# Conditioning columns 128 wide, and a reordered start, in a two-layer hybrid block

### What is the reference?

```python
h = x
cond = jax.nn.silu(c)
for l in range(DEPTH):                       # DEPTH = 2
    ada = (cond @ w_ada[l] + b_ada[l]).reshape(bsz, 9, 1024)
    u = modulate(h, norm_pre[l, 0], ada[:, 0], ada[:, 1])   # rmsnorm(h) * gain * (1 + scale) + shift
    y = swiglu(u, ffn1_w_up[l], ffn1_w_down[l])             # 1024 -> 2 x 2816 -> 1024
    h = h + 0.5 * ada[:, 2][:, None, :] * rmsnorm(y, norm_post[l, 0])
    ...
```

### Which lines change?

The columns of the conditioning are made 128 times side by side: the product's moving operand is the vector repeated (`to_broadcast([P, P])`), or all of `ones`, and VectorE reads one of the 128. The ten row loads of the first layer are issued by SyncE between the loads of x and by ScalarE ahead of everything; those of the second layer, and the one-hot table, come from ScalarE after the first weights are split, and are turned and placed separately. SyncE issues the first weights right behind two conditioning blocks. Silu comes ahead of the roots. The first two chunks are split in two halves each, and the products of slices 0 to 3 wait for the first half alone. The products of slice 4 go ahead of the last sum, and the split of the third chunk's low part ahead of the last gains. A loop of filler products is added with a count of zero.

```diff
+FILLERS = 0
+ROWS_BY_SYNC = {1: (8, 9), 2: (6, 7), 3: ()}
+ROWS_BY_ACT = (0, 1, 2, 3, 4, 5)
 FIRST_ORDER = [("k", half, k) for half in range(2) for k in range(2)] + \
-    [("columns", 5), ("sum", 1), ("line",), ("columns", 6), ("k", 0, 2), ("k", 1, 2), ("sum", 2), ("k", 0, 3), ("k", 1, 3),
-     ("columns", 7), ("sum", 3)] + [("k", half, k) for k in range(4, KT) for half in range(2)]
+    [("columns", 5), ("rows", 1), ("sum", 1), ("line",), ("columns", 6), ("k", 0, 2), ("k", 1, 2), ("sum", 2), ("k", 0, 3), ("k", 1, 3),
+     ("columns", 7), ("k", 0, 4), ("k", 1, 4), ("sum", 3)] + [("k", half, k) for k in range(5, KT) for half in range(2)]
...
# SyncE
             for t in range(TB):
                 sp.dma_start(h[:, t, :], x.rearrange("a (c t) d -> c (a t) d", t=TB)[:, t, :]).then_inc(x_loaded[t], 16)
+                if t:
+                    for n in ROWS_BY_SYNC[t]:
+                        load_row(sp, 0, n)
             load_first_ada(0)
             load_first_ada(4)
-            for l in range(DEPTH):
-                load_rows(l)
             load_first_weights(0)
             load_first_weights(1)
...
# TensorE
                         if kind == "line":
                             pe.wait_ge(line_loaded, 32)
+                            pe.wait_ge(const_ready, 4)
+                            pe.wait_ge(rows_placed, DEPTH)
...
                         if k == 0:
+                            pe.wait_ge(front_lo, half + 1)
+                        if k == KT // 2:
                             pe.wait_ge(lo_split[s].sem, lo_split[s].of(L, (c0 + half) // 2 + 1))
...
-                place = 16 + 2 * (n // 4) + t
-                return bank[COLUMN_BANK[n % 4]][:, place:place + 1]
+                place = 2 * (n // 4) + t
+                return bank[COLUMN_BANK[n % 4]][:, place * P:(place + 1) * P]
...
-                        m = pe.matmul(column(n, t), first_ada_w[n][:, k, t * P:(t + 1) * P], cond[:, k:k + 1], start=k == 0, stop=k == KT - 1)
+                        m = pe.matmul(column(n, t), first_ada_w[n][:, k, t * P:(t + 1) * P], cond[:, k:k + 1].to_broadcast([P, P]),
+                                      start=k == 0, stop=k == KT - 1)
...
-                    m = pe.matmul(column(n, t), first_ada_acc[i][:, t * P:(t + 1) * P], ones[:, 0:1], start=True, stop=True)
+                    m = pe.matmul(column(n, t), first_ada_acc[i][:, t * P:(t + 1) * P], ones[:, :], start=True, stop=True)
...
+            def turn_rows(l):
+                pe.wait_ge(rows_loaded, 16 * 10 * (l + 1))
+                b = bank[6 + l]
+                pe.transpose(b[:, 0:72], rows_a[l][:, :], ident[0:72, 0:72])
+                pe.transpose(b[:, 72:V_LOADED], rows_b[l][:, :], ident[0:V_LOADED - 72, 0:V_LOADED - 72]).then_inc(rows_turned, 1)
+
             for t in range(TB):
+                if t == 2:
+                    turn_rows(0)
...
+            for _ in range(FILLERS):
+                pe.matmul(bank[3][:, 0:P], ident[:, :], ident[:, :], start=True, stop=True)
...
# ScalarE
+            def front_high(half):
+                act.wait_ge(raw_loaded[half].sem, 16)
+                act.activation(w_hi[half][:, 0:CHUNK_ELEMS // 2], raw[half][:, 0:CHUNK_ELEMS // 2], ACT.Copy).then_inc(front_hi, 1)
+
+            def rest_high(half):
+                act.activation(w_hi[half][:, CHUNK_ELEMS // 2:], raw[half][:, CHUNK_ELEMS // 2:], ACT.Copy).then_inc(hi_split[half].sem, 1)
+
+            for n in ROWS_BY_ACT:
+                load_row(act, 0, n)
+            act.wait_ge(c_turned, 1)
+            act.activation(cond[:, :], bank[7][:, 0:KT], ACT.Silu).then_inc(cond_ready, 1)
+            act.wait_ge(pool_start, 4)
             load_root_table()
-            act.dma_start(onehot[:, :], bucket_onehot).then_inc(line_loaded, 16)
-            act.dma_start(rel33[0:NUM_BUCKETS, :], rel_bias).then_inc(line_loaded, 16)
             for t in range(TB):
                 h_rooted(0, t)
-            act.wait_ge(c_turned, 1)
-            act.activation(cond[:, :], bank[7][:, 0:KT], ACT.Silu).then_inc(cond_ready, 1)
...
-            split(0, 0, 1)
+            front_high(0)
             first_high((0, 1))
-            split(0, 1, 1)
+            front_high(1)
+            rest_high(0)
+            rest_high(1)
+            for n in range(10):
+                load_row(act, 1, n)
+            act.dma_start(onehot[:, :], bucket_onehot).then_inc(line_loaded, 16)
+            act.dma_start(rel33[0:NUM_BUCKETS, :], rel_bias).then_inc(line_loaded, 16)
...
# VectorE
+            v.wait_ge(cond_ready, 1)
             for t in range(TB):
+                if t == TB - 1:
+                    first_sum(0, 0, 2)
                 invert_h(0, t)
                 first_scaled(t)
-            v.wait_ge(cond_ready, 1)
-            first_sum(0)
-            place_vectors()
+            first_sum(0, 2)
+            place_vectors(0)
             v.wait_ge(rows_placed, 1)
             first_gains(0)
             first_mod(0)
             first_mod(1)
-            split(0, 0, 1)
+            front_low(0)
             first_low(0)
             first_low(1)
-            split(0, 1, 1)
+            front_low(1)
             first_sum(1)
+            rest_low(0)
+            rest_low(1)
+            place_vectors(1)
             first_gains(1)
```

More of the change, by code:

```diff
@@ L354, in build @@
         const_ready, c_turned, ident_ready = sem("const_ready"), sem("c_turned"), sem("ident_ready")
+        front_hi, front_lo = sem("front_hi"), sem("front_lo")
         rows_loaded, rows_turned, rows_placed, spread_loaded, vec_steps = sem("rows_loaded"), sem("rows_turned"), sem("rows_placed"), sem("spread_loaded"), sem("vec_steps")
@@ L478, in ada_before, with load_row, rb @@
             return ada_index(L, f, j, s) + 1 - len(ada_slots(L, f))
+        def load_row(engine, l, n):
+            def rb(a, b):
+                return rows_b[l][a - 72:b - 72, :]
+            dst, src = ((rows_a[l][:, :], b_ada[l].rearrange("(k p) -> k p", p=P)),
+                        (rb(V_PRE, V_POST), norm_pre[l].rearrange("a (k p) -> (a k) p", p=P)),
+                        (rb(V_POST, V_GNORM), norm_post[l].rearrange("a (k p) -> (a k) p", p=P)),
+                        (rb(V_GNORM, V_DNORM), gla_norm[l].rearrange("(k p) -> k p", p=P)),
+                        (rb(V_DNORM, V_SD), diff_norm[l].rearrange("(k p) -> k p", p=P)),
+                        (rb(V_SD, V_BGLU), s5_d[l].rearrange("(k g) n -> k (g n)", k=4)),
+                        (rb(V_BGLU, V_BALPHA), s5_b_glu[l].rearrange("(k p) -> k p", p=P)),
+                        (rb(V_BALPHA, V_LRE), gla_b_alpha[l].rearrange("(k p) -> k p", p=P)),
+                        (rb(V_LRE, V_LIM), s5_lam_re[l].rearrange("(j g) p -> j (g p)", g=2)),
+                        (rb(V_LIM, V_LSTEP), s5_lam_im[l].rearrange("(j g) p -> j (g p)", g=2)))[n]
+            engine.dma_start(dst, src).then_inc(rows_loaded, 16)
         block = ctx.enter_context(nc.Block())
@@ L744, in first_up @@
                             continue
+                        if kind == "rows":
+                            turn_rows(what[0])
+                            continue
                         if kind == "line":
                             pe.wait_ge(line_loaded, 32)
+                            pe.wait_ge(const_ready, 4)
+                            pe.wait_ge(rows_placed, DEPTH)
                             pe.matmul(bank[7][0:N_MAPS, :], rel33[:, :], onehot[:, 0:SEQ], start=True, stop=True).then_inc(line_made, 1)
@@ L1265, in _ @@
             first_columns(4)
[L1266 to L1272, removed]
+            pe.wait_ge(pool_start, 4)
             summed_columns(0)
             pe.wait_ge(hat_by_act, KT)
+            for _ in range(FILLERS):
+                pe.matmul(bank[3][:, 0:P], ident[:, :], ident[:, :], start=True, stop=True)
             for L in range(DEPTH):
@@ L1644, in _ @@
             st = Steps(act, scalar_steps)
-            act.wait_ge(const_ready, 4)
+            def front_high(half):
[8 more added lines that the diff above has]
+            act.wait_ge(pool_start, 4)
             load_root_table()
-            act.dma_start(onehot[:, :], bucket_onehot).then_inc(line_loaded, 16)
-            act.dma_start(rel33[0:NUM_BUCKETS, :], rel_bias).then_inc(line_loaded, 16)
             for t in range(TB):
                 h_rooted(0, t)
-            act.wait_ge(c_turned, 1)
-            act.activation(cond[:, :], bank[7][:, 0:KT], ACT.Silu).then_inc(cond_ready, 1)
             for half in range(2):
@@ L2037, in _, with place_vectors @@
             R = [pscr[:, i] for i in range(12)]
[L2039 to L2043, removed]
+            def place_vectors(l):
+                v.wait_ge(rows_turned, l + 1)
+                v.tensor_copy(vec_all[:, l, 0:V_LOADED], bank[6 + l][:, 0:V_LOADED]).then_inc(rows_placed, 1)
             def place_steps():
@@ L2442, in first_gains @@
                 v.wait_ge(first_column, 2 * n + 2)
```

(22 more changed lines are left out.)

### What does the profiler show before the change?

One profiled execution on the slowest core, in us unless ns is written; L12 is line 12 of the kernel. 1 busy time (PEld: TensorE's weight loads), 2 busy tenths in 40 slices (PEclk: granted clock), 3 DMA queues, 4 the chain that ended last, 5 costly groups with the idle time before them and its releaser, 6 DMA issues. The chain is left out here.

```text
span 2584.8 us, 32227 instructions
## 1 busy us (share of the span) xinstructions
PE 2556.8 (99%) x12657; PEld 2139.1 (83%) x12657; DVE 1391.3 (54%) x2136; ACT 976.5 (38%) x1251; POOL 77.3 (3%) x61
## 2 busy tenths in 40 slices
PE   7999999999999999999999999999999999999999
PEld 6888888988877888888888888899878778888887
DVE  5788336754355568532268862386452646653323
ACT  3222225644246552222252222356442654522212
POOL 0000001300000000000000000041000000000000
PEclk7999999999999999999999999999999999999999
DMA  7775232223242237322337742232221423333222
GB/s 242 244 231 191 98 114 78 82 74 99 66 98 66 82 101 246 126 97 98 130 120 237 229 140 97 90 94 82 85 87 58 106 66 114 99 130 97 94 88 79
DMA packets 260548, 307.16 MB, mean 119 GB/s; under 512 B 18087, under 2 KB 233515, under 8 KB 260436
## 3 DMA queue, kind: packets, MB, share of 16 engines
q1 hardware_dynamic: 259904, 304.85, 36.8%
q10 hardware_dynamic: 532, 0.73, 0.1%
HBM read 303.44 MB, written 2.45 MB: 118 GB/s over the span
## 5 line engine op out<-in xcount | busy, mean ns | idle before, releaser
L647 PE MATMUL psum<-u_hi,w_both_hi 128*128 128x512 f32 (+1 forms) x2064 | 796.9, 386 | 4.8 <-DVE u_lo L1845 4.8
L649 PE MATMUL psum<-u_hi,w_both_lo 128*128 128x512 f32 (+1 forms) x2064 | 786.7, 381 | 0.0
L648 PE MATMUL psum<-u_lo,w_both_hi 128*128 128x512 f32 (+1 forms) x2064 | 785.9, 381 | 0.0
L1818 DVE TENSOR_TENSOR w_both_lo<-raw,w_both_hi 128x2048 fp32r<-128x2048 f32 x182 | 418.6, 2300 | 497.7 <-ACT w_both_hi L1292 496.8
L1292 ACT ACTIVATE w_both_hi<-raw 128x2048 fp32r<-128x2048 f32 (+1 forms) x182 | 346.2, 1902 | 610.8 <-PE psum L649 606.6
L647 PEld LDWEIGHTS psum<-u_hi,w_both_hi 128*128 128x128 f32 x2064 | 390.3, 189 | 84.9 <-issue 13.3
L649 PEld LDWEIGHTS psum<-u_hi,w_both_lo 128*128 128x128 f32 x2064 | 389.9, 189 | 75.0
L648 PEld LDWEIGHTS psum<-u_lo,w_both_hi 128*128 128x128 f32 x2064 | 390.5, 189 | 70.9
L1811 DVE SCALAR_TENSOR_TENSOR ada_acc<-ada_w,cond,ada_acc 128x256 f32<-128x256 f32 x448 | 217.2, 485 | 16.0
L647 PE MATMUL psum<-w_both_hi,g_hi 128*128 128x512 f32 x576 | 224.1, 389 | 0.0
L648 PE MATMUL psum<-w_both_lo,g_hi 128*128 128x512 f32 x576 | 224.1, 389 | 0.0
(11 more groups left out here) (371 smaller groups left out, 3252.0 us busy)
## 6 DMA issues: line engine op xcount, KB each, us to landing
raw<-in_ffn_w_up SPq DMA_DIRECT2D x88, 1024.0 KB, 5.1
ada_w<-in_w_ada SPq DMA_DIRECT2D x64, 1024.0 KB, 5.1
raw<-in_w_in SPq DMA_DIRECT2D x52, 1024.0 KB, 5.2
raw<-in_ffn_w_down SPq DMA_DIRECT2D x44, 1024.0 KB, 4.9
raw<-in_w_branch SPq DMA_DIRECT2D x12, 1024.0 KB, 5.1
first_ada_w<-in_w_ada SPq DMA_DIRECT2D x8, 1024.0 KB, 13.0
raw<-in_w_out SPq DMA_DIRECT2D x8, 1024.0 KB, 4.9
raw<-in_s_w_glu SPq DMA_DIRECT2D x4, 1024.0 KB, 5.0
```

What stands on the lines that cost most here:

```text
L647: pe.matmul(dst, hi, rhi, start=first, stop=False)
L648: pe.matmul(dst, hi, rlo, start=False, stop=False)
L649: return pe.matmul(dst, lo, rhi, start=False, stop=last)
L1818: v.tensor_tensor(w_lo[s][:, :], raw[s][:, :], w_hi[s][:, :].bitcast(F32), SUB).then_inc(lo_split[s].sem, 1)
```

### How long did it take before?

| What | Value |
|---|---|
| runs | 2582.88, 2588.78, 2589.71 us |
| the profiled execution | 2586.88 us, span 2584.8 us |
| TensorE busy | 2556.8 us (99%) |
| VectorE / ScalarE busy | 1391.3 us (54%) / 976.5 us (38%) |
| granted clock of TensorE, mean | 0.99 |
| DMA, 1st of 40 slices | 242 GB/s |

### What was expected?

TensorE was taken to bound the kernel, the change counting only through the first chunk's end: 3 + 7.85 = 10.85 us, less about half a microsecond, so 2588.8 - 10.4, about 2578 us, range 2571 to 2585.

### Faster or slower?

The edit saved 0.57% of the run time.

| What | Before | After |
|---|---|---|
| median of six runs | 2585.34 us (2580.96 to 2589.71) | 2571.29 us (2570.28 to 2572.78) |
| ratio to before | | 0.9943, 95% interval 0.9931 to 0.9954 |
| the profiled execution | 2586.88 us, span 2584.8 us | 2571.12 us, span 2569.3 us |
| TensorE busy | 2556.8 us | 2542.4 us |
| granted clock, mean | 0.990 | 0.997 |

The kernel became 14 us faster by these medians; 12 to 18 us lie in the interval. The executions of the kernel before fall into two groups: of 20 more, 11 took 2580.7 to 2582.5 us and 9 took 2587.2 to 2590.0 us, so its median moves with the share of each. Those of the kernel after stay within 2.5 us. Between the fastest executions of the two kernels (2580.72 and 2570.28 us) the difference is 10.4 us.

The account below looks back on a forecast made before the run.

Parts of the forecast that it names:

- The width was nearly free: Conditioning columns: 128 columns take at most 200 ns, about 110 at full clock, hidden under the next weight load.
- strongest case against itself: Wide columns take 220 ns, 3.4 us more per block for three blocks; late rows stop TensorE some 4 us; about 2592 us.
- the mechanism: Conditioning columns on TensorE: 128 columns are real work for the array, so the clock holds, giving back 7.85 us.
- The stretches of half clock behind the second and the last block: First chunk on TensorE: full clock gives back 3.45 + 2.35 + 2.05 = 7.85 us.
- The last term: TensorE from 62 to 67 us, at clock 0.59: full clock would give back 2.05 us.
- waits on the second layer's rows: Second layer's rows, now issued late: waits on them cost about half a microsecond of the gain.
- The start: First product, at 26.26 us before: weights asked for sooner and half a chunk split bring it an estimated 3 us earlier.
- The half clock of the first products: First 5.7 us of products: half clock left as it is, since TensorE still idles ahead of it.

### Why the kernel became faster, and where the forecast fell short

**The main cause is the granted clock of TensorE, kept up by the width of the conditioning columns.** Before, TensorE was busy without a gap in a block of one-column products (the conditioning vector with 1 MB of w_ada; 16 products, 32 instructions) for 6.9 us at a clock of 0.50, and the 4.7 us of real products (512 columns) behind them ran at 0.50 too. Around the last block of columns the clock fell again (0.73 from 57 to 62 us, 0.59 from 62 to 67 us). With 128 columns the clock stays at 1.00 from 30 us to the end of the first chunk. Put into the kernel before by itself, the width made the first chunk of the up projection end at 64.29 us instead of 74.24, and the kernel took 2574.7 us beside 2582.4 us for the one before. Taken out of the change by itself, it left 2581.3 us. So by these medians the width alone is worth 7.7 us (5 to 13 by the interval) and the new order of the start alone 1.1 us; both together brought 2585.3 to 2571.3 us in six runs each. Between the fastest executions the three gains are 7.4, 2.1 and 10.4 us.

**The width was nearly free, as forecast.** The forecast's strongest case against itself was that wide products would not hide under the weight loads and cost 3.4 us a block. A block took 3.73 us with 128 columns and 3.63 us with one, both at full clock.

**The forecast had the direction and the mechanism; the step that failed is the size of the gain, 10.4 us against 14 us by the medians.** It counted the change only through the end of the first chunk and put all that lies behind at nothing, and there the two traces differ by 3.7 us. And its terms for the first chunk itself add up to 10.35 us, where 11.82 us were measured. One by one:

- The stretches of half clock behind the second and the last block were put at 7.85 us (3.45 for the block, 2.35 for the products behind it, 2.05 for those at the end). Measured: 3.25 for the block, 2.41 for the products behind it, and 2.90 for the last sum and the products at the end, together 8.56. The last term was read from a window that began at 62 us and so missed the half clock before it (0.73 from 57 to 62 us).
- The wait of 0.47 us before the last sum and the bias line at half clock were left out. The first went with the new order (with the width alone it was still 0.51 us), the second with the clock: 0.62 and 0.46 us in their stretches.
- Half a microsecond was taken off for waits on the second layer's rows, which are loaded later now. It was not needed: no wait for them shows in the trace after.
- The start was put at 3 us earlier; the first product came 2.33 us earlier. The first products still wait 3.4 us for the low part of u and run at half clock, as forecast.
- These together, less 0.15 us lost in the first 24 products and the first block behind them, give 11.82 us at the end of the first chunk. The 3.7 us behind it lie in the differential attention: there the kernel before had 6.6 us of half clock in each layer, and the kernel after none in the first and 3.6 us in the second (from 30 us at 0.89, at 1.00 and at 0.94). All six traced executions bear this out, each of another kernel of this study with the same attention. From the end of the first chunk (and of the fillers behind it, in one) to the last instruction they took 2506.9 to 2507.0 us in the three with 1.00 in one layer and 0.94 in the other, 2509.0 us in one with 0.94 and 0.89, and 2510.6 us in the two with 0.89 in both. One of these two is the kernel before; the other is the changed kernel with 11.8 us of fillers behind its first chunk. So the change did not remove the long drops for good. What decides them in a given execution, and whether the change makes them rarer, stays open.
- The forecast also started from the median of three runs, 2588.78 us, although the trace it was read from came from an execution of 2586.88 us, and three later runs of the same kernel lay at 2580.96 to 2587.6 us. With all six runs the median is 2585.34 us. Of the 7.1 us between the forecast (2588.8 - 10.4) and the measured 2571.3 us, 3.4 are this start and 3.7 the gain. The measured time lies at the very edge of the 2571 to 2585 us that were forecast.

**The half clock of the first products is worth less than it looks.** With 15 filler products ahead of them the clock stood at 1.00 there, but TensorE then waited up to 1.42 us for the next blocks of w_ada, and the chunk ended only 0.7 us earlier, with 2572.6 us in all. The loads moved 345 GB/s in this stretch with the fillers and 344 without them, so the blocks came no faster.

**The new order is the smaller part, about 2 us.** With the width in place it moved the end of the first chunk from 64.29 to 62.42 us and the span from 2571.3 to 2569.3 us. Without the width it brought 1.1 us by the medians. That it needs the width is not shown. In the one traced execution of the new order with narrow columns the first product started at 28.8 us, later than in the kernel before, but there the clock had fallen to 0.50 ahead of the first block, behind 1.96 us of idle time, and the narrow products (6.83 us for the block) did not bring it back.

The Trainium skill, "TensorE: Matmul & The Clock Gate", section "Why this matters for your kernels", says that drops within a kernel are avoided by leaving no long idle gaps between bursts of products. The trace of the kernel before shows a drop without such a gap: TensorE was busy throughout from 31.9 to 52 us, and the clock fell from 1.00 to 0.50 near 38.5 us, behind a block of one-column products and a one-column sum, and stayed there through the next. The measurement decides: here leaving no gap did not keep the clock, and the same products 128 columns wide did.

### What carries over to other kernels?

Read the granted clock beside the busy share, stretch by stretch: an engine at 100% busy and 0.50 clock is a loss that the busy share hides. Where one-column products stand between real ones, try them wide; if weight loads fill their time anyway, as here (3.98 of 4.00 us before), it costs next to nothing (3.73 against 3.63 us a block). A gain read from one trace is to be taken off that execution's own time, and a part of the kernel that the change leaves alone can still differ between two traces. Before filling an idle stretch to hold the clock, look at what the work behind it waits for next.

### What did the runs show of the hardware?

- Blocks of 16 one-column float32 products (32 instructions) kept TensorE busy without a gap, and the clock fell in them or right behind them, or was not given back in them (0.50 for 6.90 us in the kernel before). The same blocks with 128 columns ran at 1.00 in each of the four kernels that had them.
- The six profiled executions of this study had mean clocks of 0.89 and 0.89, 1.00 and 0.94, 0.94 and 1.00, 1.00 and 0.94, 0.89 and 0.89, 0.94 and 0.89 over the 30 us in which the attention of the first and the second layer starts, with the same code there and the same wait of TensorE for the probabilities (2.7 us) ahead of each, drop or none. All that lies behind the first chunk took from 2506.9 to 2510.6 us with them. A difference of 3.7 us between two traces can be that alone.
